# A hybrid RWKV-7 and attention trunk: the recurrence's loads issued one at a time, its successor's weight tiles spread over the last rounds

## The edit

From round 2 on, each of a round's loads is issued only when the load ahead of it has landed, the first one when the value load of the round before has. In the last eight rounds (8 to 15) one ring tile is issued when the round's value load has landed; nothing waits for that tile before the next round's loads. The later loop begins at tile 8, and tiles 8 to 15 are each issued only when the tile ahead has landed, besides the wait for their slot. All amounts of data and all compute steps stay.

```diff
@@ def load(r)
                 a = r % 2
+                if r >= 2:
+                    sp.wait_ge(v_in[(r - 1) % 2], 16 * ((r - 1) // 2 + 1))
                 sp.dma_start(T0[a][:], wa_d[r][:, 0, :]).then_inc(loaded(1, r), 16)
+                if r >= 2:
+                    wait_loaded(sp, 1, r)
                 sp.dma_start(kin[a][:], kv_d[SP_K, hp][:, cols]).then_inc(loaded(0, r), 16)
+                if r >= 2:
+                    wait_loaded(sp, 0, r)
                 if a and r >= 3:
                     sp.wait_ge(rk_r, hp)
                     sp.wait_ge(bon_r, hp)
                 sp.dma_start(T5[a][:], wa_d[r][:, 1, :]).then_inc(loaded(2, r), 16)
                 if r >= 2:
                     sp.wait_ge(tv_f, r - 1)
+                    wait_loaded(sp, 2, r)
                 sp.dma_start(vin[:, r % 2, :], kv_d[SP_V, hp][:, cols]).then_inc(v_in[r % 2], 16)
...
             for r in range(1, NR):
                 load(r)
-
-            for n in range(NC_TILES):
+                n = r - (NR - RING)
+                if n >= 0:
+                    sp.wait_ge(v_in[r % 2], 16 * (r // 2 + 1))
+                    sp.dma_start(ring[:, n, :], wt[NT_A - 1 + n]).then_inc(cw_in[n], 16)
+
+            for n in range(RING, NC_TILES):
+                if n < 2 * RING:
+                    wait_load(sp, n - 1)
                 if RING <= n < N_SPLIT + RING:
                     wait_split(sp, n - RING)
```

## The computation

```python
# T = 1024 positions, D = 1024, 16 heads of 64
def wkv7_scan(r, decay, k, v, a, b):            # state S: (heads, 64, 64)
    def step(S, inp):
        r_t, w_t, k_t, v_t, a_t, b_t = inp
        sa = einsum('bhvk,bhk->bhv', S, a_t)
        S = S * w_t + sa[..., None] * b_t + v_t[..., None] * k_t
        return S, einsum('bhvk,bhk->bhv', S, r_t)
    return lax.scan(step, S0, xs)[1]

for i in range(2):                              # layer 0: RWKV-7, layer 1: attention
    h = rmsnorm(x, norm_g[i, 0])
    h = rwkv7_time_mix(h, ...) if i == 0 else swa_sink_attention(h, ...)
    x = x + rmsnorm(h, norm_g[i, 1])
    h = swiglu_ffn(rmsnorm(x, norm_g[i, 2]), ...)   # D_FF = 2816
    x = x + rmsnorm(h, norm_g[i, 3])
```

## Baseline

| | |
|---|---|
| time, median of 3 runs | 1131.44 us (1128.51 to 1204.33) |
| profiled execution | 1127.4 us, slowest core's span 1125.6 us |
| spans of the 8 cores | 1110.9 to 1125.6 us |
| busy share PE / DVE / ACT / POOL | 88% / 57% / 49% / 24% |
| `T`, `kin`, `vin`, `T_b`, `kin_b` (256 KB), issue to landing | 5.0, 4.6, 3.5, 3.3, 3.7 us |
| `ring` (512 KB), issue to landing, median | 4.7 us |
| instruction queues q8 and q14 | 1.90 and 0.22 MB in 143 packets |
| ACT reads an even round's key / POOL its key with the rate | 451.6 us / 464.5 us |
| first read of a ring tile (ACT) | 656.5 us |
| issue of ring tile 8, the first that reuses a slot / first read | 663.3 us / 713.6 us |

### Profiler output for the unedited kernel

How to read it: one execution, slowest core, us unless ns; L and a number is a source line. 1 busy time by engine, 2 the same in 40 slices (tenths; PEclk the granted TensorE clock), 3 DMA queues, 4 the chain that set the end, 5 groups by cost and what they waited for, 6 DMA issues and landing times.

```text
span 1125.6 us, 33139 instructions; the slowest of 8 cores (1110.9 to 1125.6 us)
## 1 busy us (share of the span) xinstructions
PE 988.1 (88%) x14510; PEld 852.8 (76%) x14510; DVE 639.3 (57%) x999; ACT 548.5 (49%) x1044; POOL 267.8 (24%) x277
## 2 busy tenths in 40 slices
PE   3999999999578878878777778999999999799997
PEld 2857777877466666666666657899999989589997
DVE  2792114223266877878878563666556665546553
ACT  3233335332166766767667471454444453445553
POOL 0000110013225454445454322032223210200000
PEclk9999999999689999999999888999999999899999
DMA  8422343431212112021022322265555543357992
GB/s 248 147 77 94 150 151 149 150 121 57 66 40 78 46 37 70 12 78 51 32 79 55 110 66 99 82 205 180 187 188 178 180 157 97 129 188 256 330 326 81
DMA packets 45039, 141.41 MB, mean 126 GB/s; under 512 B 4768, under 2 KB 6944, under 8 KB 44896
## 3 DMA queue, kind: packets, MB, share of 16 engines
q1 hardware_dynamic: 39360, 119.29, 32.9%
q0 software_dynamic: 5392, 19.89, 4.5%
q10 hardware_dynamic: 144, 0.11, 0.0%
HBM read 121.97 MB, written 17.30 MB: 124 GB/s over the span
## 4 chain that ended last, share of the span: by engine, by line
PE 67%; issue 14%; DVE 6%; POOL 6%; ACT 5%; DMA 1%; DVEq 0%; POOLq 0%; ACTq 0%
PE ps L757 64%; POOL SP L725 3%; PE ps L918 2%; DMA h<-xT 1%; DVE Wc L1974 1%; POOL XT L719 1%; POOL Kc L715 1%; ACT XT L1557 1%; POOL T L694 1%; ACT XT L1554 1%; DVE y L2116 1%; DVE X L1970 1%; DVE T L2022 1%; DVE cwl L2071 1%; ACT T L1618 0%
## 5 line engine op out<-in xcount | busy, mean ns | idle before, releaser
L1657 ACT ACTIVATE cwh<-ring 128x1024 fp32r<-128x1024 f32 x108 | 112.3, 1055 | 101.6 <-PE ps L757 101.5
L757 PE MATMUL ps<-xhl,cwh 128*128 128x256 f32 x768 | 139.7, 284 | 1.9 <-DVE xhl L2134 1.9
L2071 DVE TENSOR_TENSOR cwl<-ring,cwh 128x1024 fp32r<-128x1024 f32 x86 | 103.7, 1223 | 56.5 <-ACT cwh L1657 53.7
L757 PEld LDWEIGHTS ps<-xhl,cwh 128*128 128x128 f32 x768 | 119.9, 192 | 2.7 <-issue 2.6
L757 PE MATMUL ps<-xhl,cwl 128*128 128x256 f32 x384 | 108.6, 283 | 0.0
L746 POOL TENSOR_TENSOR cwl<-ring,cwh 128x1024 fp32r<-128x1024 f32 x22 | 52.9, 2406 | 154.6 <-ACT cwh L1657 154.6
L725 POOL TENSOR_SCALAR SP<-S,pend 128x64 f32<-128x64 f32 x112 | 61.5, 549 | 116.0 <-DVE S L1987 98.4
L1835 DVE TENSOR_TENSOR wl<-wst,wh 128x1024 fp32r<-128x1024 f32 x16 | 21.8, 1359 | 117.8 <-ACT wh L1440 114.9
L757 PE MATMUL ps<-xh,wh 128*128 128x512 f32 x256 | 81.8, 401 | 0.0
L757 PE MATMUL ps<-xl,wh 128*128 128x512 f32 x256 | 79.4, 391 | 0.0
L757 PE MATMUL ps<-xh,wl 128*128 128x512 f32 x256 | 78.9, 389 | 0.0
(11 more groups left out here) (261 smaller groups left out, 2348.5 us busy)
## 6 DMA issues: line engine op xcount, KB each, us to landing
ring<-wt SPq DMA_DIRECT2D x134, 512.0 KB, 4.7
wst<-wt SPq DMA_DIRECT2D x26, 512.0 KB, 3.8
craw<-wt SPq DMA_DIRECT2D x26, 512.0 KB, 6.0
kv_scratch<-ost POOLq DMA_DIRECT2D x16, 512.0 KB, 3.1
wa_scratch<-ost POOLq DMA_DIRECT2D x16, 512.0 KB, 2.9
T<-wa_scratch SPq DMA_DIRECT2D x16, 256.0 KB, 5.0
vin<-kv_scratch SPq DMA_DIRECT2D x16, 256.0 KB, 3.5
T_b<-wa_scratch SPq DMA_DIRECT2D x16, 256.0 KB, 3.3
```

The source lines that it names most:

```text
L757: return pe.matmul(o, a, b, start=start, stop=stop, skip_group_check=True)
L1657: act.activation(c_hi_tile(n), loaded_tile(n), ACT.Copy).then_inc(cw_hi, 1)
L2071: dve.tensor_tensor(c_lo_tile(n), loaded_tile(n), c_hi_tile(n).bitcast(F32), ALU.subtract).then_inc(cw_lo, 1)
```

## Timing with the edit

New time over old: 0.9904, so faster.

The changed kernel takes 1117.93 us (median) against 1128.51 us for the kernel before, measured in turn on the same chip, seven times each. The ratio is 0.9904, with a 95% interval of 0.9879 to 0.9929: 10.8 us less, by 8.0 to 13.7 us. In some executions of either kernel one die runs at a lower granted clock and the time is longer (1164.82 and 1176.43 us among the seven of the changed kernel), and all ratios here leave these out.

The account below looks back on a forecast made before the run. In the recurrence no engine is full; a chain of waits through all four engines bounds it. The terms 6.8 + 1 + 3.5 - 4 give 7.3 us less, from 1131.4 to about 1124 us, range 1114 to 1134.

Parts of the forecast that it names:

- serial loads cost nothing: Recurrence: one-at-a-time loads lie off the chain of waits and land before their readers; 0 us lost.
- the burst of weight tiles costs 6.8 us of stalls and 1 us of clock: Burst of eight ring tiles: removing it returns TensorE stalls of 4.4 + 2.4 us and 1 us of slow clock.
- The clock's part: After the burst of ring tiles, granted clock 0.50 for 5 us; removing the burst returns 1 us.
- thinner loads save 3.5 us in the rounds: Recurrence, TensorE's waits after even rounds' loads: about 0.5 us saved in each of 7 even rounds, 3.5 us.
- the eight weight tiles give back 4 us: Recurrence: eight single ring tiles amid the rounds lose about 0.5 us each, 4 us.
- The way in which it might have been slower: Ring tiles beside first loads delay fetches 2 us in each of eight rounds; 16 us lost against 8 won, about 1139.

## Review

### Why the prediction was right, and which terms were off

The prediction was 1124 us with a range of 1114 to 1134; 1117.93 us were measured. Its mechanism, late instruction blocks behind bursts of transfers, was right. Its sum, 7.3 us less, was too small by 3.5 us against the measured 10.8 (8.0 to 13.7); another 2.9 us between 1124 and 1117.93 are the kernel before, 1131.44 us in three runs and 1128.51 in seven.

**The main cause.** A burst of transfers keeps TensorE's next block of instructions from arriving. TensorE then stands still with all its operands at hand, and the engines behind it too. The profile's instruction queue brought 116 blocks of 16.4 KB, and TensorE has 256 records for each. All 122 of its waits of more than 1.55 us that nothing in the profile ends, between 300 and 690 us on 48 core traces, lie at the same place in such a block. Before, the blocks came every 4 us in quiet stretches but 9 us apart twice while eight weight tiles of 512 KB were in the queue, with stalls of 4.43 and 2.43 us on the slowest core and a longest one of 3.3 to 5.5 us on every core. After, the blocks there come at most 6.1 us apart on any core, and the longest stall is 0.6 to 2.4 us. In the stage behind the rounds of the recurrence (VectorE's scan of round 14 to the first split of a weight tile) the waits at block boundaries, summed from 0.3 us up, fell from 7.8 to 2.3 us on the mean of the cores, and the stage from 73.3 to 67.8 us. With the tiles' spreading alone the kernel took 4.1 us less, with the loads' serial issue alone 4.4 us less. When a burst of eight DRAM-to-DRAM copies was put into the changed kernel at the old place, the stalls came back (8.3 us on average over the cores, the longest of each) and it took 17 us more. So writes into SBUF are not what it takes. When the old burst was only paced, one tile at a time at the same place, 3.9 us were won with nearly the same bytes over the stretch. So the bytes as such are not it either: what counts is how many transfers wait at a time, or how full they keep the DMA engines, which no run separates.

**Step: serial loads cost nothing.** Right. The loads were to land 8 to 14 us ahead of their readers, the value load a pair of rounds ahead. In fact the loads in series landed after 2.5 to 4.4 us on the slowest core, mostly less than the 3.3 to 5.0 us counted, and after up to 5.5 us where a weight tile went out beside them; no wait for a load shows in the rounds.

**Step: the burst of weight tiles costs 6.8 us of stalls and 1 us of clock.** The mechanism was right, the size too large. The stage behind the rounds became 5.2 us shorter on average over the cores when only the tiles were spread, 5.5 us shorter with both changes, and 6.9 us shorter when they were spread behind serial loads (74.7 to 67.8 us). The 6.8 us were the stalls of the slowest core, and 2.3 us of waits at block boundaries stay after the change. The clock's part cannot be seen in the stage's length: its waits shrank by 5.4 us and it by 5.5. The clock itself did change: in the stretch of 30 us the granted clock was 0.83 on the two slowest cores before, and it is 1.00 after on six of eight. Before, TensorE had been idle for over 4 us, and behind that it ran fully busy at 0.50, the lower level of 1.2 GHz, for 5 us.

**Step: thinner loads save 3.5 us in the rounds.** It agrees with what was measured: 4.4 us (1.9 to 6.9) for the whole kernel with the serial loads alone, and 3.7 us in the rounds (scan of round 2 to scan of round 14, mean of the cores, 268.6 to 264.9 us), of which 2.4 us are fewer waits at block boundaries. The 3.7 us are one execution against one, and two executions of the same instructions differed there by 2.5 us.

**Step: the eight weight tiles give back 4 us.** The sign was right, the size probably too large. Beside loads that still go out three at a time they added 3.0 us of waits at block boundaries and 2.5 us to the rounds (268.6 to 271.1 us). Beside serial loads the rounds became 1.0 us longer in one execution (264.9 to 265.9 us) and 3.5 us in another with the same instructions up to there (268.4 us). Whether a tile costs less beside serial loads than beside three at a time is therefore not shown.

**Where it was luck.** For the spreading of the tiles the prediction counted 6.8 + 1 - 4 = 3.8 us, and 4.1 us were measured. Both parts were too large, 7.8 for 5.2 and 4 for 2.5 us, and the two errors nearly cancelled.

**What the sum left out.** Each change alone came out close to its terms (3.8 and 3.5 us forecast, 4.1 and 4.4 measured), the two together 2.3 us above their sum of 8.5 us, which the intervals leave open. The stalls were those of one core, and the time is that of the slowest of eight. Over the executions that the ratios compare (those of the kernel before are the ones beside the experiments), the mean core went from 1119.1 us (24 executions of the kernel before) to 1109.8 us (5 of the changed one), 9.3 us less, and the slowest from 1124.8 to 1114.2 us, 10.6 us less. So 1.3 us of the gain are a smaller spread between the cores.

**The way in which it might have been slower** did not happen: weight tiles beside each round's first loads were to delay the fetches by 2 us in each of eight rounds. The waits at block boundaries grew by 3.0 us for all eight tiles together, 0.4 us each.

**Open.** The runs do not tell whether a block waits inside the DMA engines or for the DRAM behind them, since each burst used both. The packet that brings a block is itself hardly longer: 0.9 to 1.8 us in the 32 us of the burst before and 0.9 to 2.1 us with the DRAM copies, against 0.9 to 1.9 us in the rounds before. So the delay lies ahead of the packet's start. Why the copies from DRAM to DRAM cost more than the weight tiles is only argued: their packets are about 32 KB against 4 KB, and they also write DRAM.

### What to carry to other kernels

Where an engine runs through many small instructions (here about 54 weight loads and matmuls per us of the rounds), a weight load or matmul that waits for "issue" in the same microseconds in which the DMA engines are full is a sign of instruction fetches behind data. Look at the instruction queue's packets in short windows: a gap far above their usual distance, with the restart 2 to 3 us behind the next packet, supports it. Count the engine's instructions between two such waits: a whole number of blocks (here 256 records each) confirms it. Then issue loads one at a time where the readers leave slack for it, and give prefetches that nobody awaits soon to quiet stretches, one piece at a time; no byte has to be saved for a gain.

### What was not expected

- Four loads of 256 KB in series took 2.6 to 3.1 us each on core 3 (from 429.18 us). Before, the three that an even round issues together landed after 4.8 to 5.3 us, so serial issue delays the last of them less than the single latencies counted, 3.3 to 5.0 us, suggest.
- A burst of 4 MB from DRAM to DRAM stopped a core's TensorE for 9.88 and then 6.65 us, though no instruction of the kernel needed its data.
- After such a stop the granted clock was 0.50 in each of the windows from 626 to 646 us, and TensorE was busy for 4.94 of 5 us with 67 matmuls in the last of them. So a stall can be paid twice, as idle time and again as slow matmuls. The second part is small here: of the 17.4 us by which this stage grew, 15.7 are waits at block boundaries.
- Waits for an instruction block did not vanish in the rounds: 10.7 us of them are left per core after the change, of 12.1.
